# Reordering a trunk kernel: pooling difference in two parts, pointwise product ahead of the last mean, the row's Silu at the fifth gate

**Profiler page.** The page is one execution under the profiler, slowest core; times in us unless marked ns, Lnnn a source line. Parts: engine busy times, 40 slices in busy tenths (PEclk is TensorE's granted clock), DMA queues, the critical chain, the costliest instruction groups (busy, mean ns, idle before and its releaser), DMA issues.

```text
span 829.9 us, 13500 instructions; the slowest of 8 cores (825.0 to 830.4 us)
## 1 busy us (share of the span) xinstructions
PE 760.4 (92%) x4800; PEld 350.8 (42%) x4800; DVE 391.1 (47%) x637; ACT 313.2 (38%) x531; POOL 130.6 (16%) x162
## 2 busy tenths in 40 slices
PE   0278999899999999999999999889999999999994
PEld 0123445444444444444444454534344444444441
DVE  4336465677464646532237565666744111121144
ACT  3255454777711111131235336586921111111211
POOL 1214431201011010011124070300100000011110
PEclk9689999999999999999999999999999999999998
DMA  9999991787979999459998983380974434249993
GB/s 177 162 204 185 169 166 44 108 148 132 151 122 156 153 150 158 71 80 150 153 143 135 157 141 77 50 154 29 147 133 76 78 75 86 36 70 142 152 194 134
DMA packets 33310, 104.73 MB, mean 126 GB/s; under 512 B 2272, under 2 KB 3040, under 8 KB 32736
## 3 DMA queue, kind: packets, MB, share of 16 engines
q0 software_dynamic: 28928, 92.22, 69.9%
q1 hardware_dynamic: 4320, 11.67, 4.5%
HBM read 190.84 MB, written 5.24 MB: 236 GB/s over the span
## 4 chain that ended last, share of the span: by engine, by line
PE 78%; DMA 6%; DVE 6%; issue 4%; ACT 3%; POOL 2%; DVEq 0%; ACTq 0%; SPq 0%; POOLq 0%
PE ps L483 46%; PE ps L792 18%; PE ps L761 4%; DMA wring<-w_ada 4%; PE ps L536 3%; DMA xT_sb<-xT 2%; DVE ntmp L1149 1%; DVE xT_sb L1376 1%; PE ps L613 1%; PE ps L489 1%; PE ps L472 1%; PE ps L464 1%; DVE xT_sb L1155 1%; ACT sqb L831 1%; ACT L1058 1%
## 5 line engine op out<-in xcount | busy, mean ns | idle before, releaser
L483 PE MATMUL ps<-hT,wring 128*128 128x512 bf16 x1984 | 447.4, 383 | 10.7 <-DMA wring<-w_rq 3.5
L483 PEld LDWEIGHTS ps<-hT,wring 128*128 128x128 bf16 x1984 | 193.0, 98 | 250.2 <-issue 28.6
L792 PE MATMUL ps<-arena,wring 128*128 128x512 bf16 x704 | 152.6, 379 | 0.0
L1385 DVE TENSOR_TENSOR arena<-ps,arena 128x512 bf16<-128x512 f32 x88 | 60.8, 691 | 170.5 <-PE ps L483 166.2
L1058 ACT ACTIVATE arena<-ps 128x512 f32<-128x512 f32 x88 | 52.5, 597 | 225.7 <-PE ps L483 225.7
L1376 DVE SCALAR_TENSOR_TENSOR xT_sb<-ps,mod,xT_sb 128x512 f32<-128x512 f32 x64 | 48.0, 750 | 130.4 <-PE ps L792 109.9
L792 PEld LDWEIGHTS ps<-arena,wring 128*128 128x128 bf16 x704 | 68.9, 98 | 83.1
L831 ACT ACTIVATE sqb<-xT_sb 128x512 bf16<-128x512 f32 x80 | 46.6, 621 | 124.3 <-DVE xT_sb L1376 110.4
L761 PE MATMUL ps<-yTm,wring 128*128 128x512 bf16 x256 | 57.7, 379 | 1.8 <-ACT yTm L996 1.8
L1125 DVE CUSTOM_DVE_ANT_0 yTm<-yTm,arena,sp_sb 128x1024 bf16<-128x1024 bf16 x44 | 54.6, 1277 | 0.0
L1481 POOL DMA_DIRECT2D wring<-w_ffo x32 | 22.9, 714 | 190.0 <-PE ps L792 98.8
(11 more groups left out here) (150 smaller groups left out, 572.1 us busy)
## 6 DMA issues: line engine op xcount, KB each, us to landing
wring<-w_ffi POOLq DMA_DIRECT2D x22, 1024.0 KB, 10.3
wring<-w_ffo POOLq DMA_DIRECT2D x32, 704.0 KB, 8.2
yTm<-w_ada POOLq DMA_DIRECT2D x15, 1024.0 KB, 11.9
wring<-w_ada POOLq DMA_DIRECT2D x6, 1024.0 KB, 21.7
wring<-w_dg POOLq DMA_DIRECT2D x4, 1088.0 KB, 20.4
xT_sb<-xT SPq DMA_DIRECT2D x4, 1024.0 KB, 14.6
wring<-w_wo POOLq DMA_DIRECT2D x4, 1024.0 KB, 17.4
yT<-xT_sb SPq DMA_DIRECT2D x16, 256.0 KB, 4.5
```

The lines of the kernel that those rows point to most:

```text
L483: ins = e.matmul(pst[:], lhsT=wv_kt(kt), rhs=hT[:, kt, HS[half]], start=(kt == 0), stop=(kt == 7))
L792: ins = e.matmul(pst[:], lhsT=wv[:, j, :], rhs=act[:, j, HS[half]], start=(j == 0), stop=(j == 21))
L1385: e.tensor_tensor(out=act[:, j, HS[half]], in0=big.of('Up', l, j, half)[:], in1=sgt[:, n % 2, :], op=ALU.mult).then_inc(big.by_dve.mark('U ...
```

**Timings so far.**

| | us |
|---|---|
| median of 3 runs | 832.84 (831.11 to 834.34) |
| the profiled execution's own time | 832.41 |
| spans of its cores | 825.0 (core 2) to 830.4 (core 5) |
| PE busy | 760.4 (92% of the span) |
| DVE, ACT, POOL busy | 391.1, 313.2, 130.6 |

**Reference program.**

```python
h = _rms_norm(x, g_norm1) * (1.0 + sc1) + sh1
a, uv, p, r = jnp.split(h @ w_in, ...)
# conv group: gate, depthwise convolution over 31 taps, then over 256 channels
hn = (hf - mu) * lax.rsqrt(var + EPS) * ln_g + ln_b
ya = jax.nn.silu(hn) @ pw                       # "pointwise product"
# pool group, windows 2, 4, 8, 16, one per 64 channels
outs.append(mean - pf[:, :, sl])                # "pooling difference"
yc = einsum('blgc,gcd->blgd', d, pool_w) * pool_scale
# retention group: per head of 64 channels
on = (o - mu) * lax.rsqrt(var + EPS)            # "mean" of the retention output
yd = jax.nn.silu(g) * on
x = x + ga1 * (concatenate([ya, yb, yc, yd]) @ w_out)
gt, up = jnp.split(h2 @ w_ffn_in, 2)
x = x + ga2 * ((jax.nn.silu(gt) * up) @ w_ffn_out)
```

**Change tried.** Only the order within three engines' lists changes; no instruction is added or removed.

1. DVE, attention: the pooling difference of the first 128 channels (`ti` = 0), which stood whole behind the masks of c = 4, is split. Its first part follows `dve_c_mean` at c = 5, its second part the masks of c = 7.
2. PE and ACT, gated: `pw(0, 1)` goes ahead of the last retention mean on PE, and ahead of both squares on ACT.
3. ACT, feed-forward: the row's Silu goes from n = 0 to n = 4.

```diff
@@ pe_gated
             branch(1, 1)
+            pe_pw(e, l, 0, 1)
             pe_o_mean(e, l, 1, 1)
-            pe_pw(e, l, 0, 1)
@@ act_attention
+            act_pw(e, l, 0, 1)
             act_o_sq(e, l, 0, 1)
-            act_pw(e, l, 0, 1)
             act_o_sq(e, l, 1, 1)
@@ act_ffn
-                if n == 0:
+                if n == 4:
                     e.wait_ge(row_in.sem, row_in.at(l))
                     e.activation(out=silu_row, in_=c_row, func=AF.Silu)...
@@ dve_attention
                 if c == 2:
                     dve_edges(e, l, 1)
-                    dve_pool_diff(e, l, 1)
-                elif c == 4:
-                    dve_pool_diff(e, l, 0)
+                    dve_pool_diff(e, l, 1, 0, 1)
                 elif c == 5:
                     dve_c_mean(e, l, 0)
+                    dve_pool_diff(e, l, 0, 0)
                 elif c == 6:
                     dve_o_mean(e, l, 0, 0)
                     dve_o_mean(e, l, 1, 0)
+                elif c == 7:
+                    dve_pool_diff(e, l, 0, 1)
```

More of the change, by code:

```diff
@@ L1229, in dve_state, with dve_pool_diff @@
                 e.tensor_tensor(out=kept[:, i // 2, :], in0=stmp, in1=U, op=ALU.add).then_inc(turn.by_dve.mark('U', l, i // 2), 1)
-        def dve_pool_diff(e, l, ti):
-            for gl, src in ((0, pA), (1, pB)):
+        def dve_pool_diff(e, l, ti, *groups):
+            for gl in groups:
+                src = (pA, pB)[gl]
                 r = slice(gl * 64, (gl + 1) * 64)
```

**Outcome.** The kernel now needs 1.1% less time.

The changed kernel takes 822.99 us, the kernel before on the same chip 832.27 us (medians of 6 runs each): 9.3 us less, ratio 0.9888 [0.9871, 0.9904]. The forecast was 823.2 us with a range of 820.0 to 829.0. In some executions, of either kernel, the cores of one die run at a lower mean clock and the time is much longer (915.04 us in one of these six); the ratios leave such executions out.

A forecast was written before the change was run, and what follows sets the result against it. PE, busy 92% of the span, was taken as the bound, so only its waits and lower-clock stretches could be won: 7.0 + 0.7 + 1.9 = 9.6 us for edits 1, 2 and 3, giving 823.2 us, range 820.0 to 829.0.

The forecast's parts named there:

- the 2.06 us stall is gone with 0.1 to 0.2 us to spare: Attention, PE ahead of the first retention mean: DVE's subtraction ends at 532.0, before PE comes at 532.24.
- A new wait of 0.1 to 0.2 us: Attention, PE ahead of the second L645: the first retention mean on DVE ends at 535.1, plus hand-over.
- the stall's share: Attention, core 5: the part of edit 1's gain from the stall itself, 1.91 us per layer.
- The clock's share: Attention, core 5: the part of edit 1's gain from the lower clock level behind the stall, 1.63 us per layer.
- The second part and the gate: DVE behind the masks of c = 7: idle time covers the second part; without it up to 1.3 us per layer.
- the mechanism foreseen: Gated stage: projection starts 0.8 to 1.2 us earlier, a wait of about 0.5 us appears before L651, 0.33 us remains.
- The sum: Whole kernel: edits 1, 2 and 3 give 7.0 + 0.7 + 1.9 = 9.6 us, to 823.2 us.
- core 5 should stay about the slowest: Spans of the cores: those whose clock does not fall gain only 6.3 us but start lower (825.0 for core 2).
- The lower clock level stays: Rival, attention: stall goes, but the slowest core keeps its stretches at 0.50; gain 6.4 us, time 826.4; chance 0.14.
- DVE's lateness moves on: Rival, attention: DVE is later than laid out by 1.9 us, edit 1 gives 0; time 830.2; chance 0.12.
- The chunk lands late: Rival, PE's L464: load `('ada', 0, 8)` late, every us past 160.6 costs one, slower by 0.5% at 174.4; chance 0.04.
- The estimate of 1.2 us: Room kept by chunk `('ada', 0, 8)` if POOL's loads come 1.0 us sooner; otherwise 0.2 us.

The follow-up runs named there:

- e1: Kernel before with only the pooling difference's split, the pointwise product and the row's Silu left in their old places; 825.38 us, ratio 0.9925.
- e7: Changed kernel without the split: whole pooling difference of the first channels behind the masks of c = 7; 823.2 us, ratio 0.9889.
- e2: Kernel before with only the pointwise product's move ahead of the last retention mean (PE) and the same swap on ACT; 830.59 us, ratio 0.9991.
- e3: Kernel before with only the row's Silu moved from n = 0 to n = 4 on ACT; 829.47 us, ratio 0.997.
- e4: Changed kernel, but the first part of the pooling difference stays behind the masks of c = 4; 823.43 us, ratio 0.9909.
- e6: Changed kernel without the split: whole pooling difference of the first channels behind the subtraction at c = 5; 825.7 us, ratio 0.9919.
- e9: Changed kernel with one ACT pool-product copy ahead of each retention variance, and layer 0's chunk 9 product some 7 us later; 822.72 us, ratio 0.9887.
- e12: Changed kernel with ACT's pool-product copies ahead of the variances, part 1's gate ahead of the convolution's second mean, chunk 9's product one tile later; 820.64 us, ratio 0.9869.

**Why the prediction was right, and where its steps missed.**

**Edit 1.** The step "the 2.06 us stall is gone with 0.1 to 0.2 us to spare" held, on all cores and in both layers. "A new wait of 0.1 to 0.2 us" ahead of the second L645 did not come: I had laid the subtraction and the first part end to end by their lengths, 1.27 and 1.3 us, but the next instruction on DVE starts 1.19 us after each (523.39, 524.58, 525.77), and so the first retention mean ends 0.14 us ahead of PE. So the stall's share is 2.05 us per layer (11.72 - 9.67), not 1.91, and 6.90 us stand where I had 7.04. The clock's share of 1.6 us per layer came as forecast on core 5 (stall and clock together 13.26 - 9.68 = 3.58 us in layer 0 and 13.35 - 9.67 = 3.68 in layer 1, where the sum had 3.5 each). e1 alone measured 6.7 us by the medians (6.2 by the ratio), where the sum had 7.0.

**The second part and the gate.** Covered, as predicted; e7 shows that I took the cover for smaller than it is.

**Edit 2.** 0.39 and 0.33 us against 0.33 per layer, and with the mechanism foreseen: the projection starts 0.94 us early (core 6) and 0.45 us comes up ahead of L651 for ACT's L968.

**Edit 3.** 0.94 us in each layer, exactly the time by which the Silu had put off ACT's next instruction; the wait of 0.55 us that is left is what was predicted. At its new place it costs nothing, as ACT still idles ahead of G's Silu and behind the row's. Core 5, ACT by time:

```profile
217.35 0.60 ACT L1058 ACTIVATE arena<-ps 128x512 f32<-128x512 f32 x1 [1.02 <-PE ps L483]
217.85 1.05 ACT L1062 ACTIVATE arena<-arena 128x1024 bf16<-128x1024 f32 x1
220.81 0.60 ACT L1058 ACTIVATE arena<-ps 128x512 f32<-128x512 f32 x1 [1.91 <-PE ps L483]
```

**The sum.** On core 5 the parts measure 3.58 + 0.37 + 0.94 and 3.68 + 0.33 + 0.94, together 9.84 us, where the forecast had 9.6. Its span fell by more, 12.1 us (830.4 to 818.3), since this core also came 2.4 us sooner to the first mean (148.27 and 145.85 us), ahead of anything that the edits touch. The step "core 5 should stay about the slowest" missed: the slowest is core 6, whose clock had fallen in both layers too. Its parts add up to 9.67 us, but it came 1.9 us later to the first mean, and its span fell by 7.2 us only (827.3 to 820.1). Core 2, whose clock had not fallen, measures 6.7 us where the forecast had 6.3. The sum also took the device time as 2.0 us more than the longest span, as in the profiled execution before; after the change it is 3.2 us more (823.34 and 820.1). So the parts are right to some tenths, while the start moves a core by about 2 us either way and the rest by 1 us. That the median lands within 0.2 us of the forecast is in part luck.

**The rivals.** *The lower clock level stays*: it does not. In the kernels that keep the 2.06 us stall, 22 of 48 stalls (before, e2 and e3; eight cores, two layers) are followed by a stretch at 0.50; in the eleven profiled executions where no wait at this place is longer than 1.36 us, none of 176 is. Of these only e4 (0.44 us) and e6 (1.36 us) have a wait of note at all. *DVE's lateness moves on* is what e6 does, with 1.44 us; in the change PE waits for DVE only the 0.15 us at L662 that it had waited before (0.16). *The chunk lands late*: chunk 8 kept 3.1 us of room on core 5. The estimate of 1.2 us had POOL's 1.0 us in it, which came; the other 2.0 us is a shorter transfer on this core. Over the cores the room is 1.0 to 4.1 us, and 1.1 us on core 6, the slowest. The mechanism was right one load further on: chunk 9 has lost its room and costs up to 0.7 us on single cores. I had looked at the first load behind the change alone.

**The port.** When the first part of the difference stands at c = 4 again (e4), one of the four POOL corrections is long again, 1.95 us for the four against 0.97 in the change, e1, e6 and e7. The other four corrections of each layer are long in every kernel: on core 5 after the change they take 4.60 us from 104.97 on, beside DVE's L1208, whose two inputs lie in SBUF too. These rows agree with what the Trainium skill, page "SBUF — State Buffer", section "Who interferes with whom", says: a VectorE instruction with two inputs in SBUF contends with a GpSimd instruction that reads SBUF, and the second to issue is blocked.

**What to carry to other kernels.**

A stall is worth more than its length where the clock falls behind it, and on the slowest core both count; compare a core whose clock fell with one where it did not to get the two prices apart. When an edit brings an engine forward, follow every load that comes after it, not only the first. A load that is issued sooner need not land sooner: chunk 9 was issued some 3.4 us sooner and landed no sooner, so its room shrank by about the gain. A piece of work that fills a wait is a part of the schedule, and moving it for its own sake opens the wait (e9); read ahead of which instruction it must stay (e12).

**What the runs showed of the hardware.**

The granted clock falls to 0.50 behind a stall of 2.06 us in some cases and not in others, on the same chip and in the same program: core 5 in e2 has 1.00 in this stretch of layer 0, core 2 in the same execution 0.83:

```profile
150.00:160.00 10.00, 9.05 (x119) 4.55 (x120) 6.82 (x11) 9.31 (x15) 0.06 (x1) 1.00 1.03 164
```

```profile
150.00:160.00 10.00, 7.58 (x75) 3.70 (x76) 5.78 (x10) 6.59 (x10) 0.00 (x0) 0.83 1.04 137
```

In layer 1 the fall is rarer than in layer 0 (3 of 8 against 7 of 8 before, 1 of 8 against 5 of 8 in e2 and in e3). What decides it for a single core was not settled. Nor was it tried where between 1.36 and 2.06 us it begins; the 1.36 us wait of e6 stands ahead of the second retention mean, about three us further on.
